# Plain fp32 gather and scatter with the gates in the scatter matrix, and 16 KB rows for experts 7 to 13

## What was changed

The gather and the scatter become plain fp32, one product for each, without high and low parts; DVE makes no low parts any more. The gates leave the activations and go into the scatter matrix. The activations are turned by eight 64 x 64 products in the array's diagonal quarters, in place of two transposes of 128 x 128, so that the down weights keep four rows of a partition side by side. Gate, up and down of experts 7 to 13 are loaded by one DMA each in rows of 16 KB, which waits for the whole slot; the other experts keep two halves in rows of 8 KB. The diff, cut to its core:

```diff
+WHOLE = (7, 14)
...
 def gathered_part(k, t):
-    for part in range(2):
-        mm = pe.matmul(B[rows_bank(k)][:, :], HSP[part][:, t, k:D:KD], PH[:, t, :], start=(t + part == 0),
-                       stop=(t + part == TT))
+    mm = pe.matmul(B[rows_bank(k)][:, :], HN[:, t, k:D:KD], PH[:, t, :], start=(t == 0), stop=(t == 1))
...
 def turned_back():
-    for c in range(2):
-        mm = pe.transpose(B[6][:, c * P:(c + 1) * P], US[:, c:2 * P:2], ident)
+    for f in range(KF):
+        for j in range(2):
+            r = slice(j * BLK, (j + 1) * BLK)
+            mm = pe.matmul(B[6][r, f * BLK:(f + 1) * BLK], US[r, f:2 * P:KF], ident[r, r], start=True, stop=True)
...
-def scatter(par, t, stop=False, ready=None):
-    for part in range(2):
-        if ready is not None:
-            pe.wait_ge(sem(ready[part]), NE * (l + 1))
-        for half in range(2):
-            r = slice(half * BLK, (half + 1) * BLK)
-            mm = pe.matmul(B[sum_bank(t, half)][:, :], PT2[r, par, tok(t)], (YS, PHT)[part][r, par, :],
-                           start=False, stop=stop and part == 1)
+def scatter(par, t, stop=False):
+    for half in range(2):
+        r = slice(half * BLK, (half + 1) * BLK)
+        mm = pe.matmul(B[sum_bank(t, half)][:, :], PT2[r, par, tok(t)], YS[r, par, :], start=False, stop=stop)
...
+def load_whole(e, m):
+    n = u0 + 3 * e + m
+    half_reusable(n, 1)
+    load(srcs, l * NE + e, m, unit(n), landed(n)[0])
...
 def load_down(e):
     n = u0 + 3 * e + 2
+    if in_one(n):
+        load_whole(e, 2)
+        return
...
+        elif WHOLE[0] <= e < WHOLE[1]:
+            load_whole(e, 0)
+            load_whole(e, 1)
+            load_down(e - 1)
...
-    dve.scalar_tensor_tensor(out=US, in0=AG, scalar=GATES[:, par:par + 1], in1=gu[:, 256:512],
-                             op0=ALU.mult, op1=ALU.mult).then_inc(done, 1)
+    dve.tensor_tensor(US, AG, gu[:, 256:512], ALU.mult).then_inc(done, 1)
...
+def scatter_gates(par, col, done, matches=None):
+    stepped(dve.scalar_tensor_tensor(out=SPREAD, in0=SROW.rearrange("p c s -> p (c s)"), scalar=col,
+                                     in1=WROW.rearrange("p c s -> p (c s)"), op0=ALU.is_equal, op1=ALU.mult), matches)
+    dve.tensor_tensor(PT2[:, par, :], SPREAD[:, 0:SEQ], SPREAD[:, SEQ:2 * SEQ], ALU.add).then_inc(done, 1)
```

More of the change, by code:

```diff
@@ L54, with in_one @@
 OUTSIDE = (U_MOE0 + 8, U_MOE1 + 8)
+WHOLE = (7, 14)
 def expert_units(u0):
     return [u0, u0 + 1] + [u0 + n for e in range(1, NE) for n in (3 * e, 3 * e + 1, 3 * e - 1)] + [u0 + 3 * NE - 1]
+def in_one(n):
+    return any(u0 + 3 * WHOLE[0] <= n < u0 + 3 * WHOLE[1] for u0 in (U_MOE0, U_MOE1))
 def place_units():
@@ L71, in place @@
         landed[n] = firsts[s]
-        if any(u0 <= n < u0 + 3 * NE for u0 in (U_MOE0, U_MOE1)):
+        if any(u0 <= n < u0 + 3 * NE for u0 in (U_MOE0, U_MOE1)) and not in_one(n):
             seconds[s] += 16
@@ L164 @@
             "copies": ["rows", "tanh", "y_out"],
-            "vectors": ["spread", "gates", "ag", "act", "first_onehots", "onehots", "hidden", "y_low"]}
+            "vectors": ["ag", "act", "matches", "onehots", "hidden"]}
 def ov_count(b, step):
@@ L231, in build @@
             pass
-        with nc.sbuf_tensor("rows_split", [P, 2, TT, D], F32R) as HL:
+        with nc.sbuf_tensor("normalised_rows", [P, TT, D], F32) as HN:
             pass
@@ L235, in build @@
         WROW = sb("token_gates", [P, 2, SEQ])[:, :, :]
-        YS = sb("expert_outputs", [P, 2, FF], F32R)
+        YS = sb("expert_outputs", [P, 2, FF])[:, :, :]
         ACTO = sb("hidden_turned_odd", [P, KF, BLK])[:, :, :]
@@ L239, in build @@
         SPREAD = sb("spread_gates", [P, 2 * SEQ])[:, :]
-        PTMP = SPREAD[:, 0:SEQ]
-        PT2 = sb("scatter_onehots", [P, 2, SEQ], F32R)
+        PT2 = sb("scatter_gates", [P, 2, SEQ])[:, :, :]
         TH, US = (sb(name, [P, 256])[:, :] for name in ("gate_tanh", "hidden"))
         AG = C[:, C_COSR:C_COSR + 256]
-        PHT = sb("gather_onehots", [P, TT, SLOTS], F32R)
+        PH = sb("gather_onehots", [P, TT, SLOTS])[:, :, :]
         with nc.sbuf_tensor("ple_weights_first", [P, D], F32) as WP0:
@@ L250, in build @@
         WP1 = XD[:, D:2 * D]
-        GATES = sb("slot_gates", [P, 2])
         ZERO = sb("zero_column", [P, 1], F32R)
@@ L318, in build @@
         COMPARED = [ar(4096 + 160 * t, 4256 + 160 * t).rearrange("p (n i j) -> p n i j", n=G + 1, i=E) for t in range(TT)]
-        PH = PHT[:, :, :]
-        HSP = [HL[:, part] for part in range(2)]
         GRID = [SPREAD[:, n * 128:(n + 1) * 128] for n in range(2)]
@@ L426, in load @@
                 else:
-                    sp.dma_start(dst.rearrange("p (j n) -> p j n", j=2), s.rearrange("(j p c) d -> p j (c d)", j=2, c=2))\
-                        .then_inc(done, 16)
+                    sp.dma_start(dst, s.rearrange("(p f) d -> p (f d)", p=P)).then_inc(done, 16)
             def experts(l, u0):
@@ L436, in load_half @@
                     else:
-                        src = s[256 * half:256 * half + 256, :].rearrange("(p c) d -> p (c d)", c=2)
+                        src = s.rearrange("(p f) d -> p (f d)", p=P)[:, half * 2048:(half + 1) * 2048]
                     sp.dma_start(dst, src).then_inc(done, 16)
@@ L453, in outside @@
                 def outside(f):
-                    s = srcs[2][l * NE + 2][256 * (f // 2):256 * (f // 2) + 256, :].rearrange("(p c) d -> p c d", c=2)
-                    sp.dma_start(H[:, f - 2, :], s[:, f - 2, :]).then_inc(sem("down2_rest_landed"), 16)
+                    s = srcs[2][l * NE + 2].rearrange("(p f) d -> p f d", p=P)
+                    sp.dma_start(H[:, f - 2, :], s[:, f, :]).then_inc(sem("down2_rest_landed"), 16)
+                def load_whole(e, m):
+                    n = u0 + 3 * e + m
+                    half_reusable(n, 1)
+                    load(srcs, l * NE + e, m, unit(n), landed(n)[0])
                 def load_down(e):
                     n = u0 + 3 * e + 2
+                    if in_one(n):
+                        load_whole(e, 2)
+                        return
                     for half in range(2):
@@ L481, in experts @@
                         sp.wait_ge(sem("side_second_stored"), 32 * (l + 1))
-                        sp.dma_start(XD[:, :], srcs[2][l * NE + 2][0:256, :].rearrange("(p c) d -> p (c d)", c=2))\
+                        sp.dma_start(XD[:, :], srcs[2][l * NE + 2].rearrange("(p f) d -> p (f d)", p=P)[:, 0:2 * D])\
                             .then_inc(sem("down2_landed"), 16)
@@ L948, in gathered_first @@
                     pe.wait_ge(sem("onehots_ready"), 2 * l + t + 1)
-                    pe.wait_ge(sem("hs_low"), 3 * l + 1 + t)
+                    pe.wait_ge(sem("rows_normalised"), 2 * l + t + 1)
                     for k in range(4):
@@ L953, in gathered @@
                 def gathered(k):
-                    pe.wait_ge(sem("hs_low"), 3 * l + 3)
                     if k == 6:
@@ L997, in down @@
                         for half in range(2):
-                            mm = pe.matmul(bank[half * BLK:(half + 1) * BLK, :], hid[:, 2 * (f % 2) + f // 2, :],
+                            mm = pe.matmul(bank[half * BLK:(half + 1) * BLK, :], hid[:, f, :],
                                            rows(f)[:, half * 512:(half + 1) * 512], start=(f == 0), stop=(f == KF - 1))
@@ L1037, in wait_second @@
                     for n in ns:
-                        s, w = second_landed(n)
-                        pe.wait_ge(s, w)
+                        if n in SECOND:
+                            s, w = second_landed(n)
+                            pe.wait_ge(s, w)
                 def second_half(e, n):
@@ L1059, in scattered @@
                     pe.wait_ge(sem("pt2_ready"), NE * l + e - 1)
-                    pe.wait_ge(sem("ys_low_ready"), NE * l + e - 1)
+                    pe.wait_ge(sem("ys_ready"), NE * l + e - 1)
                     if e == 2:
@@ L1090, in step @@
                         if v() >= 2 and e < NE:
-                            pe.wait_ge(sem("ys_low_ready"), v(-1))
+                            pe.wait_ge(sem("ys_ready"), v(-1))
                         def second():
@@ L1144, in experts @@
                 with pe.If(novf > 0):
-                    pe.wait_ge(sem("ys_low_ready"), NE * (l + 1))
+                    pe.wait_ge(sem("ys_ready"), NE * (l + 1))
                     pe.drain().then_inc(ov_sem(l, "used"), 1)
@@ L1156, in experts @@
                         down(B[7], ACTT[0], lambda f: W[:, 2, f * D:(f + 1) * D], lambda: None, None).then_inc(ov_sem(l, "products"), 1)
-                        ov_wait(pe, l, b, "y_low")
+                        ov_wait(pe, l, b, "y_out")
                         ov_wait(pe, l, b, "onehots")
@@ L1163, in experts @@
                 pe.wait_ge(sem("pt2_ready"), NE * (l + 1))
+                pe.wait_ge(sem("ys_ready"), NE * (l + 1))
                 for t in range(TT):
```

(43 more changed lines are left out.)

## The program it belongs to

```python
gates = g_onehot[:, :, None] * (g_w[:, None] * e_gate)[:, None, :]
out = jnp.zeros_like(t)
for gi in range(MOE_GROUPS):
    hg = jnp.einsum('td,edf->tef', t, w_gate[gi])
    hu = jnp.einsum('td,edf->tef', t, w_up[gi])
    act = jax.nn.silu(hg) * hu * gates[:, gi, :, None].astype(t.dtype)
    out = out + jnp.einsum('tef,efd->td', act, w_down[gi])
```

## The kernel as it stood

| | |
|---|---|
| measured time, median of 3 | 730.15 us |
| the profiled execution, its own time | 729.28 us |
| its span in the trace | 727.5 us |
| PE busy | 707.7 us (97%) |
| DVE busy | 277.8 us (38%) |
| ACT (ScalarE) busy | 149.2 us (21%) |
| moved by DMA | 250.89 MB, mean 345 GB/s |

### Its profile

How to read it: one execution, slowest core, us unless ns; L and a number is a source line. 1 busy time by engine, 2 the same in 40 slices (tenths; PEclk the granted TensorE clock), 3 DMA queues, 4 the chain that set the end, 5 groups by cost and what they waited for, 6 DMA issues and landing times.

```text
span 727.5 us, 8400 instructions
## 1 busy us (share of the span) xinstructions
PE 707.7 (97%) x3182; PEld 329.6 (45%) x3182; DVE 277.8 (38%) x683; ACT 149.2 (21%) x365; POOL 26.4 (4%) x47
## 2 busy tenths in 40 slices
PE   9999999999999999989999999999999999998996
PEld 6488454564333333333445545464333333332344
DVE  1213361544427242422322557363435424242224
ACT  3000241341111111110331144242111111110132
POOL 0600000000000000000000000000000000000000
PEclk9999999999999999999999999999999999999999
DMA  9997448869999999999999851569999999999941
GB/s 344 373 294 283 183 173 326 341 241 410 425 420 421 419 423 419 421 420 423 401 381 408 341 204 71 185 242 387 421 422 420 421 420 422 421 420 422 405 163 59
DMA packets 50666, 250.89 MB, mean 345 GB/s; under 512 B 4713, under 2 KB 5961, under 8 KB 26049
## 3 DMA queue, kind: packets, MB, share of 16 engines
q1 hardware_dynamic: 48256, 245.04, 84.1%
q0 software_dynamic: 2048, 5.07, 2.3%
q10 hardware_dynamic: 320, 0.22, 0.1%
HBM read 247.15 MB, written 4.73 MB: 346 GB/s over the span
## 4 chain that ended last, share of the span: by engine, by line
PE 85%; DMA 7%; issue 2%; SPq 2%; DVE 2%; ACT 1%; POOLq 0%; POOL 0%; ACTq 0%; DVEq 0%
PE bank L981 26%; PE bank L666 24%; PE bank L998 13%; DMA weights<-in_moe_w_down_dram 7%; PE bank L699 4%; PE bank L1019 4%; PE bank L941 2%; PE bank L893 2%; SPq L438 2%; PE bank L651 2%; PE bank L990 1%; PE bank L679 1%; PE bank L805 1%; PE bank L737 0%; PE bank L1241 0%
## 5 line engine op out<-in xcount | busy, mean ns | idle before, releaser
L981 PE MATMUL bank<-weights,expert_rows 128*64 128x512 f32 x1024 | 227.0, 593 | 6.8 <-DMA weights<-in_moe_w_up_dram 6.8
L666 PE MATMUL bank<-weights,normalised 128*128 128x512 f32 (+1 forms) x448 | 191.4, 580 | 0.9 <-DVE normalised L1637 0.7
L981 PEld LDWEIGHTS bank<-weights,expert_rows 128*64 128x64 f32 x1024 | 74.5, 137 | 149.9 <-issue 149.7
L666 PEld LDWEIGHTS bank<-weights,normalised 128*128 128x128 f32 x448 | 83.1, 190 | 91.4 <-issue 88.5
L998 PE MATMUL bank<-weights,hidden_turned_odd 128*64 128x512 f32 x256 | 58.8, 598 | 0.7 <-DMA weights<-in_moe_w_down_dram 0.7
L998 PE MATMUL bank<-weights,hidden_turned 128*64 128x512 f32 x224 | 51.5, 598 | 1.3 <-DVE hidden_turned L1957 0.6
L1477 ACT ACTIVATE gate_tanh<-bank 128x256 f32<-128x256 f32 x32 | 12.3, 384 | 190.5 <-PE bank L981 190.5
L1339 ACT ACTIVATE expert_outputs<-bank 128x512 fp32r<-128x512 f32 x32 | 19.1, 597 | 123.4 <-PE bank L998 123.4
L1987 DVE TENSOR_TENSOR gather_onehots<-bank,expert_outputs 128x512 fp32r<-128x512 f32 x32 | 22.1, 692 | 55.6 <-ACT expert_outputs L1339 55.5
L1957 DVE COPY hidden_turned<-bank 128x256 f32<-128x256 f32 x16 | 6.8, 424 | 78.5 <-PE bank L990 78.5
L1957 DVE COPY hidden_turned_odd<-bank 128x256 f32<-128x256 f32 x16 | 6.8, 425 | 78.2 <-PE bank L990 78.2
(11 more groups left out here) (265 smaller groups left out, 591.1 us busy)
## 6 DMA issues: line engine op xcount, KB each, us to landing
weights<-in_moe_w_gate_dram SPq DMA_DIRECT2D x64, 1024.0 KB, 16.0
weights<-in_moe_w_up_dram SPq DMA_DIRECT2D x64, 1024.0 KB, 16.9
weights<-in_moe_w_down_dram SPq DMA_DIRECT2D x60, 1024.0 KB, 19.8
weights<-in_even_w_in_dram SPq DMA_DIRECT2D x5, 2048.0 KB, 21.0
weights<-in_ple_w_gate_dram SPq DMA_DIRECT2D x4, 2048.0 KB, 31.3
weights<-in_even_w_out_dram SPq DMA_DIRECT2D x2, 2048.0 KB, 31.3
weights<-in_odd_w_qkv_dram SPq DMA_DIRECT2D x2, 2048.0 KB, 19.6
weights<-in_odd_w_out_dram SPq DMA_DIRECT2D x2, 2048.0 KB, 19.7
```

Of the source, the lines that this page charges most:

```text
L666: mm = pe.matmul(B[bank][:, 0:width], XT[:, k, tok(t)], w[:, k, :], start=(k == 0), stop=(k == KD - 1))
L981: mm = pe.matmul(bank[j * BLK:(j + 1) * BLK, :].rearrange("p (m f) -> p m f", m=2), rows[:, k, :], W[:, slots, a:a + FF // 2], start=(k == ...
```

## Forecast, written ahead of the run

The prediction took the weight stream, DMA saturated at 422 GB/s, to end each layer. 730.15 + 11.8 (gather) + 1.4 (last scatters) - 2.0 (gates) - 2.6 (larger rows) = 738.7 us; forecast 738.5 us, range 733.5 to 743.5.

## On the chip

The kernel now needs 6.3% more time.

The changed kernel took 776.09 us (median of 4 runs, 775.66 to 776.09) against 729.66 us of the kernel before on the same chip: ratio 1.0635, 95% interval 1.0617 to 1.0654. That is 46.4 us slower. The forecast was 738.5 us, 8.35 us above the 730.15 us that it started from.

The account below looks back on a forecast made before the run.

Parts of the forecast that it names:

- PE time within a later step is covered while it stays under 15 us: In a layer's later expert steps: longer PE work stays hidden under the stream's 15 us an expert; only delayed slot releases count.
- The scatter: In each expert's step: grows from 1.14 us to some 1.7 us, the whole step to 13.1 us, still under the stream's 15.
- the turning: In each expert's step, turning the activations: grows by perhaps half a microsecond, within a step of 13.1 us.
- The gather: Just ahead of the slot releases: sixteen products a layer cost 5.9 us more, 11.8 us for both layers.
- The larger rows: Weight loads in 16 KB rows: about 426 GB/s against 422, saving 1.3 us a layer, 2.6 us in all.
- The gates: On the path from expert 0's activations: leaving it gives back about 1 us a layer, 2.0 us in the sum.
- The tail of a layer: At a layer's end: the two last scatters cost about 0.7 us more, 1.4 us in all.

## Afterwards

### Why the forecast had the direction and missed the size

The main cause: the change makes TensorE's (PE's) step for an expert (gate and up, turning, scatter, down product) longer, 13.47 us for 12.01, in 32 steps, and PE was already as long as the weight stream over a layer. Putting the turning back alone took 21.0 us off the 46.4 us loss, putting the scatter back alone, with its gates, 23.6 us; the gather alone, added to the kernel before, cost 10.0 us. The three make 54.6 us. PE's waits for weights were 7.5 us in the kernel before, 5.9 us with the gather alone changed, and none in the changed kernel; less the 5.9 us, 48.7 us were to be expected, against 46.4 us measured. Of the 2.3 us between them, 1.2 us go if each of the seven waits that were left cost PE 0.17 us more than its counted idle time, as rows of the kernel before show it for one; the rest stays open. The profiles of the two kernels agree: PE's busy time grew by 55.8 us, its idle time fell by 9.0 us (19.8 to 10.8 us), and the span grew by 46.8 us.

- **The step that failed: "PE time within a later step is covered while it stays under 15 us".** It compared one step with one expert's load (12 against 15 us) and took the 3 us between them as free in every step. But a layer starts with about three experts' weights loaded ahead, as the nine slots hold the three matrices of three experts. From there PE has 16 experts to work through and the stream only some 13 to bring: 16 x 12.01 = 192 us against 13 x 14.9 = 194 us. In the trace of the kernel before, the stream takes 194.9 us from SyncE's issue at 157.12 us to the last down weights at 351.99 us. Both ended together, and PE stood still for weights only 3.5 us in the first layer, all of it in the last two experts. The 3 us a step weren't slack: in them PE used up the head start of three experts. With the transposes of the kernel before done three times, a step of 12.51 us already cost 6.3 us: of 15.7 us of added work some 9 us were covered, little more than the 7.5 us of waits for weights, which were all gone.
- **The scatter and the turning were also undersized.** The scatter was put at 1.7 us and takes 1.92; the turning was put at half a microsecond more and takes 0.67 more. Together the step was put at 13.1 us and is 13.47. Had steps under 15 us been covered, this would have been harmless; as they weren't, 0.37 us in 32 steps are some 12 us of the loss.
- **The gather was nearly right, and the direction rests on it.** The forecast had 11.8 us for both layers from 0.86 us for a plain fp32 product against two of 0.245 us; the trace has 10.30 us for 24 records, two to a product, and alone it cost 10.0 us, as PE's waits became shorter. The gather is thus about a quarter of the loss; most of the loss came from steps that the forecast held covered. The Trainium skill, FP8 and Floating Point Precision (TensorE Precision Notes), gives true fp32 four passes of the array. The trace comes near it, with 0.86 us for one plain product against 0.245 us for one fp32r product of the same 512 columns, 3.5 times; the passes themselves are not seen in the records.
- **The larger rows were right as a term and wrong in the sum.** The forecast had -2.6 us, though the 426 GB/s that it named, against 422 over seven experts of 6.3 MB, make 1.0 us a layer and 2.0 us in all. In the kernel before, 16 KB rows for gate and up of experts 7 to 13 (and down in one DMA) gave -2.5 us, at 424 GB/s against 421 in the window from 230 to 280 us. In the changed kernel, taking the larger rows away again changed nothing (775.96 against 776.09 us), as PE no longer waits for any weight.
- **The gates gave less than forecast.** About 1 us a layer was expected from taking them off expert 0's path. Expert 2's gate and up start 6.37 us later (183.64 for 177.27 us), where the gather's 5.93 us and one turning's 0.67 make 6.60: some 0.2 us came back.
- **The tail of a layer came out near its forecast.** The two last scatters were put at 0.7 us more a layer. From the end of the last down product to the next stage's products the chain has 5.14 us (376.95 to 382.09 us) where it had 4.25 (353.95 to 358.20 us), 0.9 us more; no run isolates it.

The warning was on the page: a chain with 85% PE and 7% DMA, and PE at 97% of the span, whose waits for weights sum to 7.5 us. A stage whose DMA share is 1.0 for 190 us is limited by the stream only if PE really waits in it.

### What to carry to other kernels

Where weights are loaded ahead, compare whole stages, not steps: all work that the engine has left against all bytes that the stream has left, from the same instant. The cover for longer work is close to the sum of the engine's waits in the trace: here there were 7.5 us of waits for weights, and some 9 us of work were covered, although each step seemed to have 3 us to spare. Work taken off an idle engine (61.8 us of DVE's busy time) buys nothing when it is paid with time on the busy one.

### What the runs showed of the hardware

- Eight 64 x 64 products against an identity in the diagonal quarters take 16 records and 1.10 us; two 128 x 128 transposes of the same data take two records and 0.43 us. The Trainium skill, TensorEngine Tiling (Array Packing), Gotcha 2: Feature Incompatibilities, has column tiling exclude transpose mode for fp32 input. No run here shows that, as a transpose in a quarter wasn't tried. In the records each of these products counts two and a transpose one.
- Transposes in a row are cheap: six took 0.92 us where two took 0.43, 0.12 us for each further one.
- Four plain fp32 scatter products (64 rows, 512 columns) take eight records and 1.92 us; eight fp32r products take eight records and 1.12 to 1.14 us. So splitting into high and low parts by fp32r costs PE less than plain fp32: 0.78 us a step, at a granted clock of 1.00 in both.
- With 16 KB rows the stream ran at 429 GB/s where 8 KB rows gave 421 in the same window of otherwise the same kernel. With gate and up alone in 16 KB rows, in the kernel before, it was 424 against 421 in that window.
